# A sixth 2 MB place in a kernel's weight ring, with a smaller scratch for GpSimd's transfers and the matrix of ones taken from a mask

## The diff under test

NSLOT goes from 5 to 6, so that `wring` has six places and the expert stages nine. A partition needs 16384 bytes more for it. [...] The two `W.defer()` calls that step over the place of `mem` each come one block later. No other instruction is changed.

```diff
-NSLOT = 5
+NSLOT = 6
@@ constants
-    parts["ones"] = np.ones((128, 128))
@@ build
-    ONES = C("ones", 128)
     UP = C("up", 128)
+    ONES = CS[:, cat_["up"] + 128:cat_["up"] + 256]
@@ sync
         weights(("qm", 0), gw[:, 4112:4624], 8, 512)
         weights(("z", 0), gw[:, 3072:3584], 8, 512)
+        weights(("z", 1), gw[:, 3584:4096], 8, 512)
         W.defer()
-        weights(("z", 1), gw[:, 3584:4096], 8, 512)
@@
         ada(14)
+        ada(15)
         W.defer()
-        ada(15)
@@ kernel
-    nc = _bacc.Bacc("TRN2", target_bir_lowering=False, num_devices=1)
+    nc = _bacc.Bacc("TRN2", target_bir_lowering=False, num_devices=1, dynamic_dma_scratch_size=4096)
```

## The program it belongs to

```python
for i in range(DEPTH):                       # block one, DEPTH = 2
    proj = rms_norm(x) @ w_in                # gdn_w_in, then nsa_w_in
    x = x + concat([mix, memory_attention(qm, mem_n, mem_w_kv[i])]) @ w_out[i]
    x = x + conv_glu(rms_norm(x), ffn_w_up[i], ..., ffn_w_down[i])
for l in range(DEPTH):                       # block two, DEPTH = 2
    mod = silu(c) @ w_ada[l] + b_ada[l]      # 6 x 1024 columns, as shifts, scales, gates
    h = rms_norm_2(x) * (1 + scale1) + shift1
    x = x + gate1 * (mlstm and attention branches of (h @ w_in[l] + b_in[l]), merged @ w_out[l])
    x = x + gate2 * hierarchical_moe(h2, ...)   # 32 experts, 2 for each token
```

## Where the time went without the edit

| what | value |
|---|---|
| median of 3 runs | 2477.59 us (2473.29 to 2483.16) |
| span of the profiled execution | 2488.0 us |
| TensorE busy | 2241.2 us, 90% |
| VectorE busy | 1085.5 us, 44% |
| ScalarE busy | 588.9 us, 24% |
| GpSimd busy | 58.4 us, 2% |
| bytes moved, mean rate | 651.38 MB, 262 GB/s |
| mean granted TensorE clock | 0.957 |

### Its profile

One profiled execution on the slowest core, in us unless ns is written; L12 is line 12 of the kernel. 1 busy time (PEld: TensorE's weight loads), 2 busy tenths in 40 slices (PEclk: granted clock), 3 DMA queues, 4 the chain that ended last, 5 costly groups with the idle time before them and its releaser, 6 DMA issues.

```text
span 2488.0 us, 31938 instructions
## 1 busy us (share of the span) xinstructions
PE 2241.2 (90%) x12996; PEld 1458.5 (59%) x12996; DVE 1085.5 (44%) x2397; ACT 588.9 (24%) x1304; POOL 58.4 (2%) x88
## 2 busy tenths in 40 slices
PE   8999999999999999999999887777799989888786
PEld 7888869846865797468764333333568744333332
DVE  4765458883463687543443222222324342222222
ACT  3331423001242320032622111111314421111111
POOL 0010000001000000002000000000002000000000
PEclk9999999999999999999998999999899989999989
DMA  7221244596922645744258999999743369999996
GB/s 278 102 74 71 85 151 165 198 346 186 330 103 112 244 167 210 300 152 147 102 208 361 427 428 427 428 428 427 274 147 115 157 263 426 428 427 428 427 427 296
DMA packets 140910, 651.38 MB, mean 262 GB/s; under 512 B 6970, under 2 KB 13418, under 8 KB 116048
## 3 DMA queue, kind: packets, MB, share of 16 engines
q1 hardware_dynamic: 138336, 642.19, 65.4%
q0 software_dynamic: 2416, 7.02, 1.2%
HBM read 647.88 MB, written 1.31 MB: 261 GB/s over the span
## 4 chain that ended last, share of the span: by engine, by line
PE 63%; DMA 24%; DVE 8%; ACT 3%; issue 1%; DVEq 0%; ACTq 0%
PE ps L106 61%; DMA wring<-in_w_up 13%; DMA AR<-in_w_up 8%; PE ps L109 2%; DVE AR L125 2%; DMA wring<-in_ffn_w_down 1%; DVE wring L129 1%; ACT AR L115 1%; DVE AR L129 1%; ACT L115 1%; ACT HT L115 1%; DVE wring L125 1%; DVE AR L120 1%; DMA wring<-in_w_ada 0%; DVE AR L133 0%
## 5 line engine op out<-in xcount | busy, mean ns | idle before, releaser
L106 PE MATMUL ps<-HT,wring 128*128 128x256 f32 (+1 forms) x2848 | 536.1, 347 | 5.5 <-DVE wring L125 4.0
L106 PEld LDWEIGHTS ps<-HT,wring 128*128 128x128 f32 x2848 | 469.2, 194 | 64.6 <-issue 6.6
L106 PE MATMUL ps<-wring,AR 128*32 128x512 f32 (+3 forms) x1344 | 334.9, 586 | 17.1 <-DVE AR L125 14.1
L106 PE MATMUL ps<-wring,MN 128*32 128x512 f32 (+1 forms) x1408 | 224.0, 646 | 61.3 <-DMA wring<-in_w_up 41.7
L115 ACT ACTIVATE AR<-ps 128x128 f32<-128x128 f32 (+6 forms) x234 | 94.6, 404 | 724.6 <-PE ps L106 666.7
L106 PEld LDWEIGHTS ps<-wring,AR 128*32 128x32 f32 (+1 forms) x1344 | 132.7, 149 | 175.2 <-issue 173.3
L106 PE MATMUL ps<-AR 128*128 128x128 f32 (+7 forms) x1432 | 211.0, 433 | 15.6 <-DVE AR L125 12.9
L125 DVE TENSOR_TENSOR AR<-ps,AR 128x512 f32<-128x512 f32 (+4 forms) x200 | 100.6, 503 | 257.2 <-ACT AR L115 164.5
L106 PEld LDWEIGHTS ps<-wring,MN 128*32 128x32 f32 (+1 forms) x1408 | 65.9, 124 | 212.8 <-issue 100.8
L141 DVE COPY HT<-ps 128x512 f32<-128x512 f32 x64 | 44.3, 692 | 327.2 <-PE ps L106 327.2
L106 PEld LDWEIGHTS ps<-AR 128*128 128x128 f32 (+5 forms) x1432 | 140.4, 174 | 56.2 <-issue 43.3
(11 more groups left out here) (172 smaller groups left out, 2134.0 us busy)
## 6 DMA issues: line engine op xcount, KB each, us to landing
wring<-in_w_gate SPq DMA_DIRECT2D x40, 2048.0 KB, 37.1
wring<-in_w_up SPq DMA_DIRECT2D x40, 2048.0 KB, 31.4
wring<-in_w_down SPq DMA_DIRECT2D x40, 2048.0 KB, 35.3
wring<-in_w_ada SPq DMA_DIRECT2D x24, 2048.0 KB, 10.5
AR<-in_w_down SPq DMA_DIRECT2D x24, 2048.0 KB, 35.4
AR<-in_w_gate SPq DMA_DIRECT2D x24, 2048.0 KB, 35.8
AR<-in_w_up SPq DMA_DIRECT2D x24, 2048.0 KB, 33.3
wring<-in_ffn_w_up SPq DMA_DIRECT2D x20, 2048.0 KB, 8.1
```

Of the source, the lines that this page charges most:

```text
L106: return Ins(self.eng and self.eng.matmul(out, lhs, rhs, start=start, stop=stop), None)
```

## A guess before measuring

The DMA stream of weight blocks was taken to bound the expert stages, TensorE the rest. The terms 4.9 + 4.9 + 2.1 + 1.8 = 13.7 us, off the median 2477.6, gave 2463.9 us, range 2457 to 2473.

## Measured

Change in run time: -0.54%.

| | before | after |
|---|---|---|
| median of 6 runs each | 2478.82 us (2473.29 to 2486.08) | 2465.39 us (2464.22 to 2468.32) |
| ratio of the times, 95% interval | | 0.9946 [0.9927, 0.9965] |
| profiled execution: span | 2488.0 us | 2464.9 us (own time 2466.74) |

The change makes the kernel 0.54% faster, 13.4 us between the medians; 13.7 were forecast.

The account below looks back on a forecast made before the run.

Parts of the forecast that it names:

- The stages: Both expert stages: w_down 2 no longer waits for an expert's product, so the stream stands one block further; 4.9 us each.
- One step on the way: Ahead of the stream in the expert stages: the idle stretch of over 8 us takes one more block of 4.9.
- The sign of the gap: Expert stages, DMA windows: the gap ahead of each unbroken 427 GB/s stretch is longer before the change than after.
- The rival of a hidden block: Expert stages: the extra block is hidden, a stage gives 0 to 2 us; about 2473 us in all, chance 0.13.
- Layer 0's down product: Block one near 534 us: ada 5 lands before VectorE is ready, so TensorE's 2.10 us wait goes; 2.1 us.
- Layer 1's down product: TensorE's waits for w_down at the last group, 0.2 (layer 0) and 1.6 us (layer 1), go; at most 1.8 us together.
- What was said to cost nothing: Ones from the mask, constants 64 KB shorter (0.15 us), smaller scratch delaying only GpSimd transfers with far-off users: no cost.
- the start of layer 1's feed-forward part: VectorE's 4.75 us wait for the first up block: no gain, since TensorE is in the output projection until 820.37.
- the rival in which only the stages gain: Only the two expert stages gain, not the small terms in block one: 9.8 us, 2467.8 us; chance 0.23.
- The rival of more than forecast: Short waits under other names shrink too, or the granted clock sits higher: another 5 to 8 us, 2457; chance 0.10.
- The rival that the bias transfers stall: GpSimd waits for each of 16 bias transfers to land, the reader waits some 30 us: 2494 us, slower; chance 0.06.
- The rival of no effect at all: Whole kernel: the sixth place does nothing; excluded beforehand by the order of SP's waits, no chance given.

Follow-up runs that it names:

- no ninth place: The change without the third place that the expert stages take from AR, so eight there and six elsewhere; 2474.52 us, ratio 0.9975 to the kernel before.
- the change once more: The changed kernel, unaltered, run again on another chip beside new runs of the kernel before; 2465.72 us beside 2476.82, ratio 0.9956.
- before once more: The kernel before, unchanged, a single further run with its profile; 2481.47 us, span 2479.5.
- scratch and ones alone: The kernel before, still five places, with GpSimd's scratch at 4096 bytes and the ones read from the mask; 2481.82 us beside 2480.72, ratio 1.0005.

## Afterwards

### Why the prediction was right

**The stages.** Right in size, and in what gives it: one more block ahead of the first that waits for an expert's product. 4.9 us were forecast for each; after against no ninth place it is 5.0 and 4.9, and with the clock alike 5.1 in layer 0 and 4.8 to 5.0 in layer 1. One step on the way was wrong and cost nothing: the extra block does not fill the idle stretch ahead of the stream. That was to shrink from over 8 us to some 4, and it grew from 9 to 12, since w_down 1 and w_gate 2 go out some 27 us ahead of w_up 2 and no longer with it, and only w_up 2 and w_down 2 are left to land right ahead of the gap (DMA is idle a first time before them, at 2 and 0 GB/s from 1270 to 1280 in the profile after). What counts for the end is the number of blocks landed at the start of the stream, and that was right. Two signs came: w_down 2 with w_up 2, and waits of TensorE for w_up that already add up to 35.6 us in the window 1440 to 1740, where before 19.5 + 18.2 = 37.7 were for w_up blocks in both tiles: much the same for each expert. The sign of the gap did not. The rival of a hidden block is out, and from the other side too: the run with four places lost a block in each stage.

**Layer 0's down product.** The wait of 2.10 us is gone as worked out, and is there in all four other profiles with five places in block one. But this term is the one that was mis-sized: 2.1 forecast, 3.6 to 3.7 us measured in four of four profiles with the sixth place, 0.0 to +0.2 in the other four. What the sum left out is the clock behind the wait. Windows of 525 to 555 us, of the profile before and of the one after:

```profile
525.00:555.00 30.00, 27.68 (x60) 11.63 (x59) 26.32 (x43) 0.00 (x0) 0.00 (x0) 0.94 1.01 381
```

```profile
525.00:555.00 30.00, 29.74 (x69) 12.75 (x68) 20.33 (x34) 0.72 (x2) 0.00 (x0) 1.00 1.04 395
```

TensorE's mean granted clock is 0.94 with the wait and 1.00 without it; the 0.94 is a stretch of 3.4 us at a granted clock of 0.50 right behind the wait, from 534.6 to 538.0 in the profile before, and half of 3.4 is 1.7 us. 2.1 + 1.7 = 3.8. The five profiles with the wait (before among them) all have 0.94 in this window and the four without it all 1.00. That the wait brings the stretch about fits nine profiles of nine. The rest of block one fits it too, with exceptions. In the profile before, TensorE has six waits of 2.10 to 5.76 us between 110 and 1290 us, and a stretch of 3.4 or 6.8 us at half clock starts within each or at most 2.1 us behind it; behind its five of 1.27 to 1.62 us there is none. But the wait of 3.17 us near 584 us has no such stretch in three of the nine profiles, one of them the change once more, and some stretches stand behind no wait. I did not put in a wait of this length by itself to show the cause.

**Layer 1's down product.** 1.8 us were forecast for both w_down waits; -1.9 here in four of four. In the waits of the kernel after, TensorE waits for no w_down in either layer. The 0.2 of layer 0 can't be told from the term above. The term is less steady than it looks: in the profile of before once more this wait was longer,

```profile
1023.20 12.23 PE L106 MATMUL ps<-wring,AR 128*128 128x512 f32 x24 [2.10 <-DMA wring<-in_ffn_w_down]
```

and 3.4 us at half clock follow it too, with a loss of 2.2 us by 1050 against the profile that the forecast was made from. Beside that execution the term would have been about 4 us.

**What was said to cost nothing** did so: the scratch, the ones and the shorter transfer of constants (ratio 1.0005), and the start of layer 1's feed-forward part, where the shifts of the profile after stay at -9.0 to -9.1 from 700 to 1000 us. For the scratch, the timeline after has two waits, 6.71 us ahead of the fourth transfer for SW and 2.16 ahead of the seventh; with the scratch of before there are none. What GpSimd waits for there the profile does not name (its rows have `issue`); none of the other transfers of GpSimd, which are 40 in the trace and not 35, has such a wait. What goes out ahead of the first wait grows with the scratch, and it goes by rows: a transfer for SW has 128 x 8 of them, so 3072 go out with 4096 bytes and 1024 with 2048; a bias transfer has 128, so 1792 go out with 2048, and with 4096 all 2048 without a wait. An estimate from these four counts, if no room comes back while the transfers go out: 1792 to 1919 rows for each 2048 bytes fit them all.

**Sum.** By the matched matmuls the change is worth 5.1 + 4.9 + 3.7 + 1.9 = 15.6 us. The medians say 13.4 on one chip and 11.1 on another. The intervals of the two ratios are 8.7 to 18.1 us and 6.7 to 14.9, so the first holds the 15.6 and the second does not quite; some 2 to 4.5 us of the sum may not be there in the median run, and what takes them back stays open. The tail behind the last w_up is not certain to be it: there all four kernels with a ninth place lose 1.6 us, since TensorE runs that product at half clock, for 3.54 us instead of the 1.92 of the earlier trace rows, in this row of the profile after:

```profile
2440.24 3.54 PE L106 MATMUL ps<-wring,MN 128*32 128x512 f32 x16 [2.97 <-DMA wring<-in_w_up]
```

But before once more lost 1.4 there and scratch and ones alone 3.3.

The medians also hide a spread. The 50 runs of the kernel before that stand beside the experiments lie between 2472.4 and 2489.7 us, with mean granted clocks of 0.973 in the shortest and 0.956 in the longest; the 18 runs of the change (six of them with the scratch of 2048) lie between 2463.2 and 2469.3. The shortest are 9 us apart and the longest 20. The kernel without a ninth place is as narrow (12 runs within 4.5 us), and scratch and ones alone as wide as before (12 within 17), so the steadiness may come with the sixth place in block one; no run singles that out.

So that the forecast of 13.7 met 13.4 this closely is partly luck: one term was 1.6 us too small, and something of that size that no term holds went the other way.

The intervals of the medians do not rule out the rival in which only the stages gain, 9.8 us. The down products do: all four profiles with the sixth place in block one gain 3.7 and 1.9 us there, and no ninth place, where they are nearly the whole gain, is 6.2 us faster, 3.5 at the least by its interval. The rival of more than forecast, 5 to 8 us from short waits or the clock, had the right mechanism at one place, at a third to a fifth of its size.

The rival that the bias transfers stall is out at 4096 bytes. At 2048 it is there in small, one wait of 12.2 us, and hidden. The rival of no effect at all is out by SP's rows.

### What to carry to other kernels

Where DMA bounds a stage, find the first block that waits for a product of the stage itself: one more place moves that point by one block, and the gain is one block's 4.9 us once for each stage, here of 96 blocks, and not once for each expert. Where compute bounds, a place is worth only the waits it removes, and that falls fast with depth (in block one some 69 us for the fifth place here and 5.6 for the sixth), so price each wait in the trace and not the place. Match instruction by instruction against a second profile of the unchanged kernel before you credit a change with what two spans differ by: here 4 to 5 us at the start were chance.

### What the runs showed of the hardware that I had not expected

- A wait of 2.1 us in a stretch in which TensorE is otherwise busy went with a loss of 3.7 us, as 3.4 us at half clock followed it (clock 0.94 in 5 of 5 windows with the wait, 1.00 in 4 of 4 without). At another place a wait of 1.62 us had no such stretch behind it and one of 2.10 us had.
- A smaller scratch makes GpSimd stand between its own transfers: with 4096 bytes for 6.7 to 7.3 us ahead of the fourth of seven transfers of 1024 rows and for 2.2 to 2.3 ahead of the seventh (six of six profiles); with 2048 (one profile) for 2.1 to 6.4 us ahead of each from the second on, and for 12.2 us ahead of the 15th of 16 of 128 rows. With the scratch of before it never stood there (three of three).
- The first 50 us of one and the same kernel ran at a granted clock of 0.93 in one execution and 1.00 in another, 4.2 us apart, of which 6.8 us at half clock make 3.4.
